# First unit of feed-forward parts f3 and b_ff1: both halves computed chunk by chunk, and the bank pairs of the last part in the other order

### What does this kernel compute?

```python
def swiglu(h, w_in, w_out):
    gate, up = jnp.split(h @ w_in, 2, axis=-1)
    return (jax.nn.silu(gate) * up) @ w_out
...
        h = h + 0.5 * swiglu(rms_norm(h, g[2]), ffn_w_in[i, 1], ffn_w_out[i, 1])
...
        h = h + jnp.einsum('bse,ed->bsd', mixed, w_o)

        hn = rms_norm_2(h, norm_ffn_g)
        hid = jnp.square(jax.nn.relu(jnp.einsum('bsd,df->bsf', hn, w_ff1)))
        h = h + jnp.einsum('bsf,fd->bsd', hid, w_ff2)
```

### What does the change do?

A new function computes unit 0 of f3_in and of b_ff1 with the chunk as the outer loop: as each chunk arrives, its three products are made for half 0 and then for half 1. The unit waits for both halves of its low weights at its start, `norm_sum` comes after both halves, and both halves are signalled in the last chunk. From b_ff1 on, the two pairs of banks swap parity: unit 0 of b_ff1 now has banks 0 and 1 where it had banks 2 and 3, and it waits until the first two of the four banks of b_o are drained, where it waited for all four. For f3 banks and drain count stay as they were.

```diff
         def bank(G):
-            return 2 * (G % 2)
+            return 2 * ((G + (G >= G0["b_ff1"])) % 2)
...
+            def first_unit(name, n, b, x, norm, drained):
+
+                U, G = U0[name], G0[name]
+                pe.wait_ge(s_lo, 2 * U + 2)
+                pe.wait_ge(s_free, drained)
+                for k in range(KC):
+                    pe.wait_ge(s_x, X0[x] + k + 1)
+                    for mi in range(2):
+                        c = mi * 1024 + k * 128
+                        last = products(PS[:, bank(G) + mi, 0:n], weights(U, ALLR, slice(c, c + 128)),
+                                        (xh[b][:, k, 0:n], xl[b][:, k, 0:n]), k == 0, k == KC - 1)
+                        if k == KC - 1:
+                            last.then_inc(s_unit, 1)
+                norm_sum(norm, n)
+
-            def project(name, n, b, x, norm=None, straight=0, wide=False, between=None):
+            def project(name, n, b, x, norm=None, straight=0, wide=False, between=None, drained=None):
...
+                        if drained and u == 0:
+                            first_unit(name, n, b, x, norm, drained)
                             continue
...
             def swiglu(f):
-                project(f + "_in", tok[f], 0, f, norm=f)
+                project(f + "_in", tok[f], 0, f, norm=f, drained=G0["f3_in"] - 1 if f == "f3" else None)
...
-            if G0["b_ff1"] % 2:
-                pe.wait_ge(s_free, G0["b_ff1"])
-            project("b_ff1", SEQ, 0, "ff", norm="ff", straight=4)
+            project("b_ff1", SEQ, 0, "ff", norm="ff", straight=4, drained=G0["b_ff1"] - 2)
```

More of the change, by code:

```diff
@@ L780, in body @@
                                 first_two()
+                            continue
+                        if drained and u == 0:
+                            first_unit(name, n, b, x, norm, drained)
                             continue
```

### What did one profiled run look like?

One profiled execution on the slowest core, in us unless ns is written; L12 is line 12 of the kernel. 1 busy time (PEld: TensorE's weight loads), 2 busy tenths in 40 slices (PEclk: granted clock), 3 DMA queues, 4 the chain that ended last, 5 costly groups with the idle time before them and its releaser, 6 DMA issues.

```text
span 1708.9 us, 40074 instructions
## 1 busy us (share of the span) xinstructions
PE 1584.6 (93%) x15940; PEld 1502.1 (88%) x15940; DVE 706.3 (41%) x1545; ACT 756.7 (44%) x1268; POOL 1078.1 (63%) x548
## 2 busy tenths in 40 slices
PE   6999968889989999999999988999988999879998
PEld 6999968679868999999999875699978987669998
DVE  4332079483546333223331387543341436443300
ACT  5444436832323444454444433554434535445532
POOL 5777846472404677777778752168867863248896
PEclk9999989897997999999999998899989999889999
DMA  6454523200012444454435631045446632215452
GB/s 238 172 174 150 197 87 128 93 26 3 3 52 99 158 178 157 161 198 173 177 138 180 207 125 50 1 163 192 165 121 198 231 130 99 75 58 189 178 211 79
DMA packets 38777, 231.27 MB, mean 135 GB/s; under 512 B 4511, under 2 KB 7680, under 8 KB 17552
## 3 DMA queue, kind: packets, MB, share of 16 engines
q1 hardware_dynamic: 34560, 225.49, 37.6%
q10 hardware_dynamic: 4112, 4.31, 1.3%
HBM read 227.09 MB, written 2.62 MB: 134 GB/s over the span
## 4 chain that ended last, share of the span: by engine, by line
PE 81%; DVE 10%; issue 5%; POOL 2%; ACT 2%; DMA 0%; DVEq 0%; SPq 0%; POOLq 0%; ACTq 0%
PE PS L748 65%; DVE PS L1856 2%; POOL wlo L702 2%; PE PS L747 2%; DVE xl L1663 1%; PE PS L958 1%; PE PS L965 1%; PE PS L973 1%; PE PS L1332 1%; ACT whi L2425 1%; DVE score L2069 1%; DVE prnb L2347 1%; PE PS L997 0%; PE PS L1308 0%; PE PS L1003 0%
## 5 line engine op out<-in xcount | busy, mean ns | idle before, releaser
L702 POOL TENSOR_TENSOR wlo<-raw,whi 128x1024 fp32r<-128x1024 f32 x472 | 1026.6, 2197 | 565.4 <-ACT whi L2425 511.1
L748 PE MATMUL PS<-xh,whi 128*128 128x272 f32 (+1 forms) x2336 | 684.2, 293 | 55.0 <-POOL wlo L702 24.3
L748 PE MATMUL PS<-xl,whi 128*128 128x272 f32 (+1 forms) x2336 | 676.2, 289 | 0.0
L748 PE MATMUL PS<-xh,wlo 128*128 128x272 f32 (+1 forms) x2336 | 675.4, 289 | 0.0
L2425 ACT ACTIVATE whi<-raw 128x1024 fp32r<-128x1024 f32 x472 | 448.6, 982 | 276.4 <-PE PS L748 238.3
L748 PEld LDWEIGHTS PS<-xh,whi 128*128 128x128 f32 x2336 | 448.9, 192 | 65.7 <-issue 32.6
L748 PEld LDWEIGHTS PS<-xl,whi 128*128 128x128 f32 x2336 | 450.1, 193 | 0.3
L748 PEld LDWEIGHTS PS<-xh,wlo 128*128 128x128 f32 x2336 | 450.2, 193 | 0.0
L748 PE MATMUL PS<-hid_h,whi 128*128 128x272 f32 (+1 forms) x960 | 276.8, 288 | 16.2 <-POOL wlo L702 16.2
L748 PE MATMUL PS<-hid_h,wlo 128*128 128x272 f32 (+1 forms) x960 | 275.9, 287 | 0.0
L748 PE MATMUL PS<-hid_l,whi 128*128 128x272 f32 (+1 forms) x960 | 275.1, 287 | 0.0
(11 more groups left out here) (373 smaller groups left out, 1587.6 us busy)
## 6 DMA issues: line engine op xcount, KB each, us to landing
raw<-w_f_in_in SPq DMA_DIRECT2D x88, 1024.0 KB, 4.8
raw<-w_f_dn_in SPq DMA_DIRECT2D x64, 704.0 KB, 4.1
raw<-w_b_ff_in SPq DMA_DIRECT2D x32, 1024.0 KB, 4.8
raw<-w_rk_k_in SPq DMA_DIRECT2D x4, 1024.0 KB, 4.9
raw<-w_rk_r_in SPq DMA_DIRECT2D x4, 1024.0 KB, 4.9
raw<-w_rk_v_in SPq DMA_DIRECT2D x4, 1024.0 KB, 4.8
raw<-w_rk_o_in SPq DMA_DIRECT2D x4, 1024.0 KB, 4.9
raw<-w_at_q_in SPq DMA_DIRECT2D x4, 1024.0 KB, 4.9
```

The source lines that it names most:

```text
L702: nc.gpsimd.tensor_tensor(wlo[U % SPL][:, part], raw[U % RAW][:, part], whi[U % SPL][:, part].bitcast(F32), ALU.subtract).then_inc(s_lo, 1)
L748: mm(out, a, b, start=start and n == 0, stop=stop and n == 2, **kw)
```

### How long did it take before?

| what | value |
|---|---|
| median of 3 runs (lowest, highest) | 1705.34 us (1704.73, 1706.39) |
| the profiled execution's own time | 1710.72 us |
| its span | 1708.9 us |
| PE busy | 1584.6 us, 93% of the span |
| GpSimd, ScalarE, VectorE busy | 1078.1, 756.7, 706.3 us |
| chain that ended last, by engine | PE 81%, DVE 10%, issue 5% |
| mean granted clock | 0.945 |
| granted clock at 1512 to 1520 us, at 1522 to 1530 us | 0.50, 1.00 |
| start of one product to the next, at 1517 us and at 1523 us | 0.21 us, 0.12 us |

### Did it help?

The edit hardly moved the run time (-0.23%).

| | before | after |
|---|---|---|
| median of 20 runs (lowest, highest) | 1703.99 us (1698.25, 1708.08) | 1699.47 us (1692.26, 1709.80) |
| ratio, with its 95% interval | | 0.9977 [0.9966, 0.9987] |
| span of the profiled execution | 1708.9 us | 1702.2 us |
| that execution's own time | 1710.72 us | 1703.97 us |

A forecast was written before the change was run, and what follows sets the result against it. PE's wait for four drained banks, then the chain from unit 0 to unit 2, bound b_ff1's start. Chain start 1520.1 plus 8.0 us put unit 2 near 1528.2, 4.4 us earlier, lasting to the end: 1701.2 us, range 1699.0 to 1704.2.

The forecast's parts named there:

- Start of unit 0: In b_ff1, unit 0 needs only the second of four banks, drained at 1509.46, where it started at 1516.04 before.
- End of unit 0: In b_ff1, unit 0 follows the chunks, the last ready at 1517.61, and ends about 1518.4 at full clock.
- the late bound: Unit 0 of b_ff1 at half clock: 48 products of 0.21 us from 1509.46 end near 1519.7.
- With the same 8.0 us unit 2 begins: In b_ff1, the chain starts about 1520.1 and takes 8.0 us as before; unit 2 begins near 1528.2, 4.4 us earlier.
- Unit 1 takes nothing away: In b_ff1, unit 1's first low weights are ready around 1520.7; at full clock it ends near 1526.5, before unit 2's weights.
- f3 is worth nothing: In f3, no gain: unit 1 starts at 1130.90 on weights whose high part ScalarE begins at 1127.36, behind its transfer issues.
- The other side: Half clock carried through b_ff1's unit 1 (another 4.5 us) into unit 2, plus a slow spell in f3: 1706.5 us.

### Why was the prediction right in its sum, and which step missed?

**The cause.** The gain is the wait from b_ff1's last input chunk (the start of its `xl`, its low part) to the first product of its unit 2, which fell from 15.37 to 10.80 us; the rest of the kernel from unit 2's drain on took 170.34 and 170.38 us. Two parts of the change make the 4.57 us only together. With the early start alone (unit 0 begins after two drained banks, its halves one behind the other) the wait was 13.84 us and the time's ratio 0.9991 [0.9979, 1.0003]; with the chunk order alone (all four banks waited for) it was 15.39 us, ratio 1.0003 [0.9984, 1.0021]. The reason is that the chain to unit 2 begins when both halves of unit 0 are done, and with that VectorE's `rstd`. From the last `xl` to `rstd` it was 7.36 us before, 5.83 with the early start alone, 7.38 with the chunk order alone and 2.04 with both. Without the early start nearly all of the 48 products lie behind the last chunk; without the chunk order half 1's 24 still do; with both only the last chunk's six are left. Of the 5.32 us won there, 0.75 was lost again on the way from `rstd` to unit 2.

**Start of unit 0: right.** It was to start when the second bank was drained, and it did: the drain ended at 1507.27 (1506.85 and 0.42), the first product came at 1507.38, and the idle time fell from 9.39 to 2.94 us.

**End of unit 0: the mechanism right, the bound taken too late.** Unit 0 was to end 0.8 us after the last chunk was ready at full clock, or 2.1 us after it if the clock stayed at its half, and the forecast went by the late bound. The clock was at its half from about 1508.1 to 1511.3 only; PE caught up with the chunks by 1512.7, waited for the sixth and the seventh, and ran the last three at full clock (1.00). VectorE began `rstd` 2.04 us after the start of the last `xl`, where 2.9 was forecast.

**"With the same 8.0 us unit 2 begins": the step that missed.** The stretch from VectorE's first instruction for `rstd` to unit 2 was carried over as it was. It took 8.01 us before and 8.76 after (1517.06 to 1525.82). The 8.0 us held only as long as ScalarE had its table loaded by then. ScalarE makes the high part of unit 1 until 1516.94 and loads the root's table until 1518.24; the root's input was there by 1517.48. Before, the load ended at 1520.41 and the root came at 1525.01, over 4 us behind it, so the load was free. With the table loaded in an earlier idle time of ScalarE the wait fell to 10.07 us, 0.73 less. That the sum came out so near is partly luck: this miss of 0.75 us and the 0.9 us of the step above nearly cancel. 11.0 us was forecast for the whole wait (1528.2 less 1517.19; its own terms, 1520.1 and 8.0, give 1528.1) and 10.80 measured, a gain of 4.57 us for 4.4 forecast.

The Trainium skill's page "ScalarE: Activation LUTs", section "What ACT_TABLE_LOAD costs", gives 1283 ns for the load and another 1380 ns of drain, 2.66 us in all. The load agrees with the row (1.28 us). The drain isn't seen here: the load starts 0.02 us after ScalarE's instruction before it ends, and the root 0.02 us after the load. The measurement decides: 1.28 us is what the load took of ScalarE, and some 0.75 us of it lay on this chain.

**Unit 1 takes nothing away: right.** Unit 1 was to be done before unit 2's weights came. Its own weights were forecast for 3.5 us after the start of the last `xl`; it began 3.54 us after it (1518.56) and was done 1.30 us before unit 2's weights came.

**f3 is worth nothing: right.** With f3 alone changed the kernel took 1704.44 us beside 1704.79, ratio 0.9999 [0.9982, 1.0016], and unit 1 of f3_in came 6.78 us after the last chunk's `xl` (6.47 before, 6.82 with the whole change). It waits for weights whose high part ScalarE began straight behind its own transfer issues each time, 3.5 us before unit 1.

**The other side** (the slow clock carried on through units 1 and 2, and a new slow spell in f3) didn't come about in the changed kernel: the granted clock was 1.00 from 1513 to 1527, and the slow spell in f3's unit 1 (0.50) had been there before (0.62). It was partly seen with the early start alone, where the clock was 0.50 through most of the chunks, 1.00 in unit 1 and 0.57 at the start of unit 2.

**The time.** The median of after, 1699.47 us, lies 1.7 us below the 1701.2 forecast. 1.35 us of that is the kernel before itself, which came out at 1703.99 over 20 runs and not at the 1705.34 of the first three. The kernel is faster beyond its interval; whether by over 0.2%, to which the forecast gave most of its chance, is not settled by 0.9977 [0.9966, 0.9987].

### What carries over to other kernels?

When a unit has to wait for inputs that come one at a time, ask what its last consumer needs: if it needs all outputs, both the start of the unit and its loop order have to fit, and either alone may gain little or nothing. When a chain is shortened at its head, look at what each engine on it did in the slack that goes away; a table load that was free became the last thing the root waited for. With runs that differ by several microseconds, time a small change in the trace from a common event to a common event, and check that what lies behind is the same.

### What did the runs show of the hardware?

The clock after a short idle time was not settled by the length of that time. Ahead of f3's unit 1 PE was idle for 2.1 to 2.5 us in all six traces. In the first 2 us or so of unit 1 the kernel before was granted 0.62 and the kernel after 0.50, but the one with f3 alone changed 1.00:

```profile
1131.00:1133.00 2.00, 2.00 (x12) 2.00 (x13) 1.84 (x2) 1.38 (x2) 2.00 (x1) 0.62 0.00 0
```

```profile
1129.40:1131.40 2.00, 2.00 (x10) 2.00 (x11) 1.87 (x2) 1.35 (x2) 2.00 (x1) 0.50 0.00 0
```

```profile
1126.50:1128.50 2.00, 2.00 (x17) 2.00 (x18) 1.79 (x2) 1.43 (x2) 2.00 (x1) 1.00 0.00 0
```

(The three fences are the kernel before, the kernel after and the kernel with f3 alone changed. The first number in brackets counts PE's products; the granted clock is the third number from the end.) The idle times were 2.08, 2.45 and 2.41 us. The second and the third kernel have the same program in f3, and so has the one with the root's table loaded early, which was granted 0.83 after 2.36 us of idle time. In these 2 us 12, 10 and 17 products are counted at 0.62, 0.50 and 1.00. What does settle the clock there is not shown.

The clock can also fall after PE has begun again. Unit 0 of b_ff1 was at the half clock from its first product on, for about 4.6 us, after the 9.39 us of idle time before; after the 2.94 us in the changed kernel its first products came at full clock, and it was at the half for about 3.3 us from some 0.7 us behind its start.

The Trainium skill's page "TensorE: Matmul & The Clock Gate", Part 1, says that the number of slow products varies from run to run of one kernel. The traces agree as far as they go: there is one of each kernel, and three with the same f3 differ. The spread of the timed runs goes with the clock: of the 20 runs of the kernel after, the two fastest (1692.26 and 1692.76 us) had a mean granted clock of 0.957 and the slowest (1709.80 us) 0.945. How much of the spread comes from it was not measured.
